# Masking stick-breaking attention after the scores instead of while they are copied

### Which function is being tuned?

```python
z = jnp.einsum('bqhd,bkhd->bhqk', q, k).astype(F32) / math.sqrt(SB_HEAD_DIM)
mask = k_pos[None, :] < q_pos[:, None]
log_keep = jnp.where(mask, jax.nn.log_sigmoid(-z), 0.0)
after = lax.cumsum(log_keep, axis=3, reverse=True) - log_keep
log_w = jnp.where(mask, jax.nn.log_sigmoid(z) + after, 0.0)
w = jnp.where(mask, jnp.exp(log_w), 0.0)
return jnp.einsum('bhqk,bkhd->bqhd', w.astype(v.dtype), v)
```

### What was edited?

The front copies the whole unit without masking. In the middle, a diagonal unit's softplus is multiplied in place by `before` on its diagonal block, and in the back its difference is cut from above by `cap` (minimum) on that block. Each of these two operations waits on a semaphore for the one before it on the same engine. `diag` lists the diagonal units; two semaphores (`sp_raw`, `arg_raw`) are added.

```diff
+    diag = [n for n, u in enumerate(UN) if u[5]]
...
@@ -984,12 +985,7 @@
                             dve.wait_ge(y_done, NT * h)
                         if u >= 5:
                             dve.wait_ge(o_done, u - 4)
-                        own = kr if UN[n][5] else 0
-                        if own < wd:
-                            mm = dve.tensor_copy(z[:kr, u % 5, own:wd], ps[:kr, Z[n % 2], own:wd])
-                        if own:
-                            mm = dve.tensor_tensor(z[:kr, u % 5, 0:own], ps[:kr, Z[n % 2], 0:own], cap[:kr, 0:own], ALU.add)
-                        mm.then_inc(z_copied, 1)
+                        dve.tensor_copy(z[:kr, u % 5, 0:wd], ps[:kr, Z[n % 2], 0:wd]).then_inc(z_copied, 1)
 
                     def middle(n):
                         kr, wd = shape(n)
@@ -997,15 +993,24 @@
                         dve.wait_ge(l_done, u + 1)
                         dve.wait_ge(z_copied, u + 1)
                         lt = l[:kr, u % 3, 0:wd]
-                        dve.scalar_tensor_tensor(out=lt, in0=z[:kr, u % 5, 0:wd], scalar=0.0, in1=lt, op0=ALU.max,
-                                                 op1=ALU.add).then_inc(sp_done, 1)
+                        mm = dve.scalar_tensor_tensor(out=lt, in0=z[:kr, u % 5, 0:wd], scalar=0.0, in1=lt, op0=ALU.max, op1=ALU.add)
+                        if UN[n][5]:
+                            mm.then_inc(sp_raw, 1)
+                            dve.wait_ge(sp_raw, len(diag) * h + diag.index(n) + 1)
+                            mm = dve.tensor_tensor(lt[:, 0:kr], lt[:, 0:kr], before[:kr, 0:kr], ALU.mult)
+                        mm.then_inc(sp_done, 1)
 
                     def back(n):
                         kr, wd = shape(n)
                         u, c0 = u0 + n, UN[n][4]
                         dve.wait_ge(c_done, u + 1)
                         zt = z[:kr, u % 5, 0:wd]
-                        dve.tensor_tensor(zt, zt, ps[:kr, C, c0:c0 + wd], ALU.subtract).then_inc(arg_done, 1)
+                        mm = dve.tensor_tensor(zt, zt, ps[:kr, C, c0:c0 + wd], ALU.subtract)
+                        if UN[n][5]:
+                            mm.then_inc(arg_raw, 1)
+                            dve.wait_ge(arg_raw, len(diag) * h + diag.index(n) + 1)
+                            mm = dve.tensor_tensor(zt[:, 0:kr], zt[:, 0:kr], cap[:kr, 0:kr], ALU.min)
+                        mm.then_inc(arg_done, 1)
 
                     def outputs(n):
                         if n < 0 or not UN[n][7]:
```

More of the change, by code:

```diff
@@ L362, in mixer @@
         with Phase(nc, "arrived0 arrived1 rounded split mm_done act_read dve_read hn_in ck_in cv_in s_in v_out k_out s_out m_out "
-                       "z_done abs_done e_done l_done z_copied sp_done hi_done lo_done c_done arg_done w_done o_done "
+                       "z_done abs_done e_done l_done z_copied sp_raw sp_done hi_done lo_done c_done arg_raw arg_done w_done o_done "
                        "osb_copied pa pd diff_done exp_done eb_done qe_exp qe_done x_done p_done masked a_done ke_done ke_copied "
@@ L367, in mixer @@
                 arrived0, arrived1, rounded, split, mm_done, act_read, dve_read, hn_in, ck_in, cv_in, s_in, v_out, k_out, s_out, m_out,
-                z_done, abs_done, e_done, l_done, z_copied, sp_done, hi_done, lo_done, c_done, arg_done, w_done, o_done,
+                z_done, abs_done, e_done, l_done, z_copied, sp_raw, sp_done, hi_done, lo_done, c_done, arg_raw, arg_done, w_done, o_done,
                 osb_copied, pa, pd, diff_done, exp_done, eb_done, qe_exp, qe_done, x_done, p_done, masked, a_done, ke_done, ke_copied,
```

### Where does the old version spend its time?

How to read it: one execution, slowest core, us unless ns; L and a number is a source line. 1 busy time by engine, 2 the same in 40 slices (tenths; PEclk the granted TensorE clock), 3 DMA queues, 4 the chain that set the end, 5 groups by cost and what they waited for, 6 DMA issues and landing times. The chain is left out here.

```text
span 2509.7 us, 38088 instructions
## 1 busy us (share of the span) xinstructions
PE 2354.5 (94%) x14242; PEld 2123.7 (85%) x14242; DVE 1419.9 (57%) x2533; ACT 1048.8 (42%) x1731; POOL 1487.4 (59%) x1526
## 2 busy tenths in 40 slices
PE   4999999999999999999989799899999999999982
PEld 4889899898898998989969577479999999999981
DVE  7265665655656657566568587524444444455334
ACT  3352734525436346263363221124444444444334
POOL 6255574665646646657467356567667667776640
PEclk9999999999999999999989799899999999999996
DMA  5201111011011111111111532399999999999995
GB/s 175 74 27 43 39 44 56 28 43 49 28 43 48 44 48 36 34 48 36 38 44 68 179 117 68 118 243 311 315 331 324 343 342 346 341 349 353 358 346 188
DMA packets 210705, 380.64 MB, mean 152 GB/s; under 512 B 25794, under 2 KB 132670, under 8 KB 210010
## 3 DMA queue, kind: packets, MB, share of 16 engines
q1 hardware_dynamic: 180330, 302.31, 34.0%
q0 software_dynamic: 30192, 75.89, 12.6%
HBM read 310.78 MB, written 76.41 MB: 154 GB/s over the span
## 5 line engine op out<-in xcount | busy, mean ns | idle before, releaser
L125 PE MATMUL ps<-xTh,w_mix_low 128*128 128x368 f32 (+1 forms) x1728 | 596.7, 345 | 1.4 <-DVE xTl L119 1.4
L126 PE MATMUL ps<-xTl,w_mix_high 128*128 128x368 f32 (+1 forms) x1728 | 569.7, 330 | 0.0
L127 PE MATMUL ps<-xTh,w_mix_high 128*128 128x368 f32 (+1 forms) x1728 | 567.2, 328 | 0.0
L2197 POOL DMA_INDIRECT xg_early<-h_d,tabq_early x304 | 315.1, 1037 | 107.4 <-issue 86.9
L125 PEld LDWEIGHTS ps<-xTh,w_mix_low 128*128 128x128 f32 x1728 | 326.3, 189 | 11.1 <-issue 7.8
L126 PEld LDWEIGHTS ps<-xTl,w_mix_high 128*128 128x128 f32 x1728 | 326.7, 189 | 9.1 <-issue 6.3
L127 PEld LDWEIGHTS ps<-xTh,w_mix_high 128*128 128x128 f32 x1728 | 326.0, 189 | 0.0
L2209 POOL DMA_INDIRECT ys_d<-yo,tab_early x114 | 210.3, 1845 | 176.1 <-DMA ys_d<-yo,tab_early 80.5
L119 POOL TENSOR_TENSOR w_mix_low<-w_mix_raw,w_mix_high 128x1024 fp32r<-128x1024 f32 x72 | 182.1, 2529 | 121.1 <-ACT w_mix_high L114 88.0
L119 DVE TENSOR_TENSOR wdl<-wd_early,wdh 128x2048 fp32r<-128x2048 f32 x64 | 146.7, 2293 | 133.6 <-ACT wdh L114 84.0
L1277 POOL TENSOR_TENSOR x_m<-x_m,kh_m 128x128 f32<-128x128 f32 (+1 forms) x272 | 123.8, 455 | 144.8 <-ACT x_m L832 144.8
(11 more groups left out here) (365 smaller groups left out, 4962.0 us busy)
## 6 DMA issues: line engine op xcount, KB each, us to landing
wd_early<-in_w_exp_down SPq DMA_DIRECT2D x64, 1024.0 KB
wg_early<-in_w_exp_gate SPq DMA_DIRECT2D x82, 512.0 KB
wu_early<-in_w_exp_up SPq DMA_DIRECT2D x82, 512.0 KB
w_mix_raw<-in_w_in SPq DMA_DIRECT2D x72, 512.0 KB, 3.8
wg<-in_w_exp_gate SPq DMA_DIRECT2D x42, 512.0 KB
wu<-in_w_exp_up SPq DMA_DIRECT2D x42, 512.0 KB
xg_early<-h_d,tabq_early POOLq DMA_INDIRECT x316
mT_d<-gs_m SPq DMA_DIRECT2D x8, 544.0 KB, 2.7
```

Source lines behind the costliest of these rows:

```text
L125: pe.matmul(out, ll, rh, start=start, stop=False)
L126: pe.matmul(out, lh, rl, start=False, stop=False)
L127: return pe.matmul(out, lh, rh, start=False, stop=stop)
L2197: pool.indirect_dma_start(out=xg[:, b, g, :], out_offset=None, in_=h2_d[:, :].rearrange("t (q n) -> (t q) n", q=4), in_offset=bass.Indirec ...
```

### How long did it take before?

| | us |
|---|---|
| median of 3 | 2505.78 |
| lowest to highest | 2505.17 to 2511.54 |
| the profiled execution | 2511.54 |
| its span | 2509.7 |
| TensorE matmul busy (PE) | 2354.5 (94%) |
| VectorE busy (DVE) | 1419.9 (57%) |
| ScalarE busy (ACT) | 1048.8 (42%) |
| GpSimd busy (POOL) | 1487.4 (59%) |

### Did it help?

New time over old: 1.0085, so slower.

| | before | changed |
|---|---|---|
| median, us (5 runs each) | 2505.78 | 2524.86 |
| lowest to highest | 2503.84 to 2511.54 | 2522.52 to 2534.57 |
| ratio, 95% interval | | 1.0085 [1.0064, 1.0105] |
| profiled execution / its span | 2511.54 / 2509.7 | 2527.42 / 2522.8 |
| last values matmul of the attention, us into the span | 1318.07 | 1334.97 |

The kernel became slower by about 19 us; the two medians alone give a ratio of 1.0076, inside the interval. In the two traces the last matmul of the eighth head's attention comes 16.9 us later; the attention and the recurrence contain the whole of the change. What follows took 1186 to 1195 us in the profiled runs of this study, in no order that goes with the change.

What follows compares the result with a forecast made beforehand. TensorE was taken to set the pace, with VectorE costing time only at uncovered waits. 3.2 us at the twelfth unit plus 3 of scattered delays, less 1 from shorter fronts, gave +5 us: 2511 us, range 2503 to 2523.

Steps and rivals of the forecast that it cites:

- scattered delays by VectorE's longer queue: In the attention, TensorE delayed here and there because VectorE has more operations queued: 3 us.
- the unlikely tail: Two or three exposed waits per head lengthened by GpSimd's interference: some 2523 us; slower by over 0.3% had chance 0.38.
- the twelfth unit: Last unit of the second query group, little cover: the minimum adds about 0.4 us per head, 3.2 over eight.
- held likewise: Diagonal units' two new operations: operations of this kind, like softplus (1.31 us on 384 columns), are held up beside GpSimd.
- undisturbed on the critical path: Each new operation in a diagonal unit estimated at 0.28 us plus 0.1 of drained pipeline when undisturbed.
- the added work: VectorE over eight heads gains 45 to 80 us, mostly hidden, since an iteration usually holds a projection of 24 matmuls.
- the gain from shorter fronts: At the start of a head, fronts with one instruction less give back 1 us.
- no change by the 0.3% bound: Whole kernel within 0.3% of its time before: chance 0.56.

Runs made afterwards that it cites:

- the minimum alone: Kernel before, with only the minimum behind the subtraction added in the back, where it changes nothing computed: 2526.82 us, ratio 1.0073 [1.0048, 1.0098].
- the multiplication alone: Kernel before, with only the multiplication by the 0/1 mask added in the middle, where it changes nothing computed: 2515.31 us, ratio 1.0012 [0.9991, 1.0032].
- the kernel with the unheld minimum: Kernel before plus only the back's minimum, its second operand read from PSUM: 2515.4 us beside 2509.36 for before, ratio 1.002 [1.0008, 1.0033].

### Why was the prediction wrong?

- **The main cause.** The change puts a minimum on 128x128, both operands in SBUF, between VectorE's subtraction and TensorE's carry. Of its 72 minima 63 began while GpSimd was inside an instruction on SBUF tensors; 53 of these were held, for 0.34 to 2.18 us, and each ended 0.14 to 0.15 us after that GpSimd instruction. In seven of eight heads the third unit's minimum meets the merge of the head before (2.48 us) and takes 2.17 us instead of 0.29, in an iteration where TensorE has one short matmul as cover; all that follows in the head comes 1.2 us later. With the same minimum reading its second operand from PSUM, every one of the 72 took 0.21 to 0.29 us, again 63 of them beside GpSimd, and the kernel lost 0.2% (2515.4 against 2509.36 us); with both operands in SBUF, the minimum alone lost 0.73% and the whole change 0.83 to 0.85%.
- **The step that failed.** The forecast was 2511 us (2503 to 2523), a loss of 5 us; it was 19 us by the medians, 16.9 in the trace. It gave 3 us to scattered delays by VectorE's longer queue, and kept GpSimd's interference for the unlikely tail (some 2523 us). That term was mis-sized: it is 1.2 us in each of seven heads at the third unit and 0.7 us in each of six at the tenth, some 13 us. With GpSimd's merge moved two units later a head took 165.2 us instead of 166.5: that is the third unit. With the minimum alone a head took 165.8 us: the tenth unit's part is present only with both new operations. It is not scattered at all: it stands in the same two places of each of these heads, as GpSimd's instructions come in the same order in each. What is left of the 16.9 us, beside the twelfth unit below, lies mostly in the last head, whose three waits for the carry grew from 7.9 to 10.0 us in all.
- **What the forecast had already read.** Softplus, with two SBUF operands, took 1.31 us where an operation with one PSUM operand took 0.55, and the forecast said that the new operations would be held likewise. It then costed them undisturbed on the critical path. GpSimd's timeline around the carries would have shown that the merge begins 0.12 us after the third unit's subtraction (449.63 against 449.51 us in the trace before).
- **Two places too few.** The forecast named the twelfth unit as the one with little cover. The third has as little, but its carry didn't wait before: it began 0.87 us after the subtraction's end, and an undisturbed minimum of 0.29 us still fits in between, as the run with the PSUM operand shows. The tenth has a projection of 24 matmuls as cover and 1.5 us of slack; the new multiplications in VectorE's queue take 0.64 of them (with the multiplication alone the slack is 0.87 us), and the minimum, held for 1.37 us, more than the rest. Slack hid both from the list of waits.
- **Right: the twelfth unit.** 0.4 us a head was forecast; the exponential comes 0.33 us later behind the subtraction, and the kernel with the unheld minimum takes 0.3 us more per head than before.
- **Right: the added work and where it is harmless.** 45 to 80 us of VectorE work were forecast, 67 were measured. With the minimum's work moved up behind softplus, two units ahead of its use, the same number of operations left a head at 164.2 us, as before (ratio 1.0015 [0.9999, 1.0032]); the multiplication alone did so too (1.0012 [0.9991, 1.0032]).
- **Not seen: the gain from shorter fronts.** 1 us was to come back at the start of the heads; the first sums of a head come 9.3 to 9.4 us after its key transposes in both traces.
- **The direction** was thought less likely than no change by the 0.3% bound (0.38 against 0.56). The tail of the forecast had the right mechanism, exposed waits lengthened by GpSimd, and nearly the time; the sum and its centre left it out.

On the cause the Trainium skill's page "SBUF — State Buffer", section "Who interferes with whom", says that a VectorE instruction with two SBUF inputs contends with a GpSimd instruction that reads SBUF, and that one with at most one SBUF input, outside the two-port modes, doesn't. By that rule the minimum is held and the same minimum with a PSUM operand is not; the traces agree, with 2.17 us and 0.29 us beside the same GpSimd instruction, and with 53 of 72 minima held against none of 72.

### What carries over to other kernels?

A small VectorE operation is costed by where its operands lie and by what GpSimd does at that moment: with both in SBUF its price on a critical path is the rest of a GpSimd instruction, here up to 2.18 us, not its own 0.29 us. Before putting one behind a subtraction that TensorE waits for, read from the timeline how much time lies between the subtraction's end and TensorE's next use of it, and what GpSimd does in that time; cover alone does not tell, as the tenth unit waited behind 24 matmuls. Then let the operation read PSUM (as the mask in the front of the kernel before did, 0.19 to 0.29 us in all 72) or put it ahead of the chain. An average of busy time, or a list of present waits, doesn't show a place whose slack is about to be used up.

### What was not expected of the hardware?

The 72 multiplications in the middle were never held (0.22 to 0.30 us), though both their operands are in SBUF. The trace shows no occasion for it: none of them overlapped a GpSimd instruction. Each follows directly on softplus, which has two SBUF operands itself and took 0.19 to 2.31 us, so the hold had been sat out in front of them; and in the meantime GpSimd had nothing to start. In 48 cases its next instruction began 0.06 us after the multiplication, which it had waited for, and in 24 it came 0.4 us or more later, put down to a sum of TensorE. So these 72 are no exception to what held the minimum, and whether a multiplication in that place would keep a waiting GpSimd instruction away can't be read from them.

A held minimum ended 0.14 to 0.15 us after GpSimd's instruction, which is half of the 0.29 us that an undisturbed one takes. What part of it is done before the hold was not tested.
